# Attention projections of a decoder layer: queries, and the local group's keys, in plain fp32 on unsplit weight chunks

## The chip, the cores and the metric

The kernel runs on 8 cores of one Trainium2 chip. There is no traffic between the cores: each core computes 64 of the 512 output tokens. The metric is the device time in microseconds of the slowest core.

## The reference

One post-norm decoder layer on x of shape (1, 512, 1024), all in fp32: dilated sliding-window attention, a LayerNorm, a gated feed-forward part with a causal convolution of width 3, and a second LayerNorm. What matters here is the attention:

```python
qkv = (h @ w_in).reshape(B_, S_, N_GROUPS, 3, HEADS_PER_GROUP, HEAD_DIM)   # 3 groups, 8 heads of 128
q = rotary(qkv[:, :, :, 0], cos, sin) * (HEAD_DIM ** -0.5)
k = rotary(qkv[:, :, :, 1], cos, sin)
v = qkv[:, :, :, 2]
for g, (window, dilation) in enumerate(((128, 1), (512, 4), (2048, 16))):
    o, lse = dilated_window_group(q[:, :, g], k[:, :, g], v[:, :, g], window, dilation)
    ...
w = jax.nn.softmax(jnp.stack(lses, axis=0), axis=0)
o = jnp.sum(w[..., None] * jnp.stack(outs, axis=0), axis=0)
return o.reshape(B_, S_, ATTN_OUT_WIDTH).astype(h.dtype) @ w_out
```

`rotary` multiplies by cosines and adds the swapped halves of the head multiplied by sines. Group 0 is the local one: a query sees the 128 positions before it. Groups 1 and 2 see every 4th and every 16th position of the whole sequence.

## The kernel before, in words

**Rows and windows.** A core has 68 query rows: its own 64 tokens and the 4 before them (the halo, for the convolution later on). For the local group it needs the keys of a window of 196 tokens: those 68 and the 128 before. For the other two groups it computes the keys of all 512 tokens, in an order by residue mod 4.

**Split products.** A product in high precision is made of three matmuls on `float32r` operands: ScalarE copies an fp32 tile into an fp32r tile (`high_half`, L696, into `wh`), VectorE subtracts that from the original (`low_half`, L842, into `wl`), and `three` (L386 to L395) does high x high (L392), high x low (L393) and low x high (L394) for each of the 8 slices of 128 of the model dimension. The feed-forward part instead multiplies plain fp32 operands with one matmul (`up_own` L616, `up_edge` L631, `down` L656); the trace has two records for each of these plain matmuls. `up_own` alternates between the two halves of the output partitions with stationary tiles 64 wide, and `up_edge` between four quarters, 32 wide.

**Steps of the first stage.** A step is a pair of heads p and a group g (`STEP`, L47, 12 of them). Here three local steps come first, then the six steps of groups 1 and 2 of pairs 0 to 2, then the three steps of pair 3, so that the fourth local step is step 9. Each step takes two 1 MB weight chunks (128 x 2048 fp32): chunk 2i for queries, chunk 2i+1 for keys. TensorE runs for each i: `project_q(i)` (68 rows stationary, 256 weight columns moving, 24 matmuls), `project_k(i, 0)` (head 0 of the pair: weights stationary, 196 or 512 tokens moving, 24 matmuls), `turn_q(i)` (two transposes of the rotated queries, L445), `scores(i-1)` (L460 local, L464 else), `turn_probs` for a pair whose three groups are done (`MERGE_AT`), and `project_k(i, 1)`.

**The way of the queries.** VectorE rotates them in row layout straight from PSUM (`rope_q`, L867 to L869, into `qrot`, with the table `rowtab`), GpSimd adds the two terms (`add_q`, L1048), TensorE turns them (L445), and ScalarE stores them in the padded layout `qpad` (`store_q`, L726), from which `scores` reads. The way of the keys: VectorE multiplies (`rope_k`, L883 to L885), GpSimd adds (`add_k`, L1053). `mask` (L895, L897) adds the mask and takes the row maximum; `exps` (L734) is the softmax's exponential on ScalarE.

**Order on the engines.** Every engine's order is written out by hand. In loop i VectorE does `rope_k(i-1, 1)`, the merge of a pair, `rope_q(i)`, `low` of two chunks, `rope_k(i, 0)` and `mask(i-1)`; ScalarE does the merge weights, `high` of two chunks, `store_q(i)`, `exps(i-1)`; GpSimd does `add_k(i-1, 1)`, `add_q(i)`, `add_k(i, 0)`. The split of the whole sequence x (`high_inputs` on ScalarE, L717, `low_inputs` on GpSimd, L1059) is done once, in the loop before the first step that needs it. SyncE issues all weight loads in the order of the chunks (`load_chunk`, L326 to L344), each after its raw slot has come free: `RAW_A` = 3 slots in the first stage, free when the chunk's low part is made. Beside them are three slots of `wh` and `wl` (`SPLITS`).

**What comes behind.** After step 11 there is a short chain (last scores, softmax, merge, turn), then 24 value steps (`weigh_inputs`, `values` L542 to L544), the output projection (L577), the first LayerNorm, and 11 rounds of the feed-forward part. The chunks from V0 on use the raw slots that come free, 19 in all.

## Time and profile before

| what | value |
|---|---|
| median of 2 timed runs | 397.27 us (390.54 to 404.0) |
| the profiled execution's own time | 377.75 us |
| its span, core 1, the slowest | 375.4 us |
| spans of the 8 cores | 369.9 to 375.4 us |
| first stage, to the last key product | about 193.7 us |
| last scores to the first whole value step | about 193.7 to 204.6 us |
| value steps, output projection, first LayerNorm | about 204.6 to 290 us |
| feed-forward part and end | about 290 to 375.4 us |

The span is the time from the first to the last instruction of one core in the profiled execution. The execution's own time is 2.35 us more. All durations in this text come from this one execution, which is shorter than the timed runs; a saving worked out from it is therefore set against 377.75 us, and only the ratio is carried to the median.

### The profile page before, as it was taken

The page shows a single profiled execution, that of the slowest core. Times are in us where ns is not written, and L with a number is a line of the kernel's source. Part 1 is how long each engine was busy: PE and PEld are TensorE (multiplying, and loading weights), DVE is VectorE, ACT ScalarE, POOL GpSimd, SP SyncE. Part 2 cuts the span into 40 slices and gives each one's busy share as a digit, 9 for nine tenths or more (in the row PEclk, how much of TensorE's full clock was granted, in tenths as well). Part 3 has the DMA queues.
Part 4 walks back from the last instruction along what each step waited for, and adds up shares of the span by engine and source line. Part 5 has one row for each costly group of instructions (what it writes and reads, how often), then busy time and mean ns, then how long its engine had stood idle before and what let it go on. Part 6 is the DMA issues. An engine that isn't in the chain of part 4 may idle for free.

```text
span 375.4 us, 6573 instructions; the slowest of 8 cores (369.9 to 375.4 us)
## 1 busy us (share of the span) xinstructions
PE 334.3 (89%) x2764; PEld 270.2 (72%) x2764; DVE 229.9 (61%) x380; ACT 141.6 (38%) x234; POOL 78.8 (21%) x54
## 2 busy tenths in 40 slices
PE   0775989999999999699976999999999999999992
PEld 0675978877878788598764889999866665656550
DVE  1658499867598598767764336999987031312333
ACT  2453635514155153242414145888870231211110
POOL 0007455446125432621610000000031000000001
PEclk9998889999999999879995799999999999999998
DMA  7979925995415607516009999986689999999601
GB/s 147 352 227 321 300 108 203 281 328 206 174 51 175 223 2 224 167 58 225 0 27 310 326 339 346 354 313 225 210 202 327 335 331 337 351 336 342 271 2 28
DMA packets 12973, 85.25 MB, mean 227 GB/s; under 512 B 1664, under 2 KB 2116, under 8 KB 3344
## 3 DMA queue, kind: packets, MB, share of 16 engines
q1 hardware_dynamic: 12400, 83.62, 67.2%
q0 software_dynamic: 384, 1.08, 1.5%
q8 instruction: 22, 0.36, 0.4%
q10 hardware_dynamic: 160, 0.13, 0.1%
q14 instruction: 7, 0.06, 0.1%
HBM read 84.57 MB, written 0.26 MB: 226 GB/s over the span
## 4 chain that ended last, share of the span: by engine, by line
PE 52%; issue 23%; POOL 9%; DVE 7%; DMA 5%; ACT 2%; SPq 0%; POOLq 0%; DVEq 0%; ACTq 0%
PE bank L392 9%; PE bank L394 9%; PE bank L393 9%; POOL qrot L1048 7%; DMA raw_a<-in_w_qk 5%; PE bank L525 4%; PE bank L542 3%; PE bank L543 3%; PE bank L544 3%; PE bank L577 3%; DVE wl L842 3%; PE bank L489 2%; PE bank L490 2%; POOL krot L1053 2%; PE bank L464 1%
## 5 line engine op out<-in xcount | busy, mean ns | idle before, releaser
L842 DVE TENSOR_TENSOR wl<-raw_a,wh 128x1024 fp32r<-128x1024 f32 x60 | 76.9, 1336 | 13.1 <-ACT wh L696 8.8
L696 ACT ACTIVATE wh<-raw_a 128x1024 fp32r<-128x1024 f32 x58 | 57.4, 1048 | 18.7 <-DMA raw_a<-in_w_qk 14.0
L392 PE MATMUL bank<-xth,wh 128*128 128x512 f32 x128 | 50.9, 397 | 0.0
L394 PE MATMUL bank<-xth,wl 128*128 128x512 f32 x128 | 50.0, 391 | 0.0
L393 PE MATMUL bank<-xtl,wh 128*128 128x512 f32 x128 | 50.0, 390 | 0.0
L1053 POOL TENSOR_TENSOR krot<-krot 128x512 f32<-128x512 f32 (+1 forms) x23 | 29.4, 1278 | 89.7 <-DVE krot L885 89.7
L392 PE MATMUL bank<-wh,xwh 128*68 128x256 f32 x96 | 29.0, 302 | 14.3 <-DVE wl L842 14.3
L1048 POOL TENSOR_TENSOR qrot<-qrot 68x256 f32<-68x256 f32 x12 | 34.1, 2845 | 28.5 <-DVE qrot L869 28.5
L542 PE MATMUL bank<-wh,yh 128*68 128x128 f32 x192 | 39.3, 239 | 0.8 <-DVE yl L959 0.7
L1001 DVE TENSOR_SCALAR cv<-bank,convp 128x64 f32<-128x64 f32 x22 | 6.5, 340 | 50.8 <-PE bank L645 50.8
L543 PE MATMUL bank<-wl,yh 128*68 128x128 f32 x192 | 36.7, 225 | 0.0
L544 PE MATMUL bank<-wh,yl 128*68 128x128 f32 x192 | 36.6, 225 | 0.0
L959 DVE TENSOR_TENSOR yl<-bank,yh 128x544 fp32r<-128x544 f32 x24 | 24.5, 1020 | 17.5 <-ACT yh L783 17.5
L783 ACT ACTIVATE yh<-bank 128x544 fp32r<-128x544 f32 x24 | 24.0, 1000 | 24.1 <-PE bank L544 22.3
L734 ACT ACTIVATE p<-p,stats 128x128 f32<-128x128 f32 (+1 forms) x24 | 9.9, 414 | 54.3 <-DVE stats L897 54.3
L616 PE MATMUL bank<-raw_b,x1t 128*64 128x256 f32 x240 | 29.1, 380 | 0.0
L393 PE MATMUL bank<-wl,xwh 128*68 128x256 f32 x96 | 28.9, 301 | 0.0
L394 PE MATMUL bank<-wh,xwl 128*68 128x256 f32 x96 | 28.8, 300 | 0.0
L392 PEld LDWEIGHTS bank<-xth,wh 128*128 128x128 f32 x128 | 24.1, 188 | 5.6 <-issue 0.8
L542 PEld LDWEIGHTS bank<-wh,yh 128*68 128x68 f32 x192 | 27.0, 141 | 1.4 <-DVE yl L959 1.1
L394 PEld LDWEIGHTS bank<-xth,wl 128*128 128x128 f32 x128 | 24.0, 188 | 5.1
L543 PEld LDWEIGHTS bank<-wl,yh 128*68 128x68 f32 x192 | 27.0, 141 | 0.5
(140 smaller groups left out, 646.1 us busy)
## 6 DMA issues: line engine op xcount, KB each, us to landing
raw_a<-in_w_qk SPq DMA_DIRECT2D x23, 1024.0 KB, 7.0
raw_b<-in_w_up SPq DMA_DIRECT2D x15, 1024.0 KB, 15.4
raw_b<-in_w_v SPq DMA_DIRECT2D x9, 1024.0 KB, 13.2
raw_b<-in_w_down SPq DMA_DIRECT2D x5, 1024.0 KB, 20.7
raw_c<-in_w_up SPq DMA_DIRECT2D x4, 1024.0 KB, 17.0
raw_a<-in_w_v SPq DMA_DIRECT2D x3, 1024.0 KB, 6.4
raw_a<-in_w_out SPq DMA_DIRECT2D x3, 1024.0 KB, 27.6
raw_a<-in_w_up SPq DMA_DIRECT2D x3, 1024.0 KB, 10.2
```

Of the source, the lines that this page charges most:

```text
L392: mm(o, sh, mh, start=i == 0, stop=False)
L393: mm(o, sh, ml, start=False, stop=False)
L394: last = mm(o, sl, mh, start=False, stop=i == n - 1)
L542: mm(o, a[:, h, :], h3[:, es_], start=s == 0 and h % 4 == 0, stop=False, skip_group_check=True)
L543: mm(o, a[:, h, :], l3[:, es_], start=False, stop=False, skip_group_check=True)
L544: last = mm(o, b[:, h, :], h3[:, es_], start=False, stop=s == V_STEPS - 1, skip_group_check=True)
L616: last = mm(bank[a * OWN:(a + 1) * OWN, UP_BANK + c % 2, 0:CW], x1t[:, k, :], w[a][:, k, :], start=k == 0, stop=k == KT - 1, skip_group_ch ...
L696: act_(wh[n % SPLITS][:, hs], raw(n)[:, hs], ACT.Copy).then_inc(high_ready, 1)
L842: tt(wl[n % SPLITS][:, hs], raw(n)[:, hs], wh[n % SPLITS][:, hs].bitcast(F32), ALU.subtract).then_inc(low_ready, 1)
L959: tt(place(yl[s % 2][:, :, :]), src, place(yh[s % 2][:, :, :].bitcast(F32)), ALU.subtract).then_inc(y_low, 1)
L1048: add(qrot[:, i % 2, 0, :], qrot[:, i % 2, 0, :], qrot[:, i % 2, 1, :], ALU.add).then_inc(q_rotated, 1)
L1053: add(krot[:, hh, 0, 0:w], krot[:, hh, 0, 0:w], krot[:, hh, 1, 0:w], ALU.add).then_inc(k_rotated, 1)
```

## The change

- All query products, and the key products of the four local steps, are done in plain fp32 on the raw chunk, one matmul where there were three, and these 16 chunks are no longer split by ScalarE and VectorE. Key products of groups 1 and 2 stay as they are.
- A query product is cut: 64 own rows by 128 weight columns for each of the two heads, written to the two halves of the output partitions, and then a tile of 32 rows (the halo and 28 more) by 128 columns in four quarters, two over each half of the model dimension. The quarters are added up in the turn.
- Queries are copied from PSUM by ScalarE (`copy_q`), turned by TensorE (one transpose, and one matmul with a table of 8 columns for the halo), then rotated by VectorE, added by GpSimd straight into `qpad`. `store_q` and `rowtab` are gone.
- Four local steps come first, then the eight of groups 1 and 2.
- Four raw slots in the first stage (`RAW_A` 4, `RAW_B` 9); a slot is free when the query or key product that reads it is done, or, for a split chunk, when its low part is made. The two halves of x in the sequence load stand between later chunks.
- The window of x is loaded to its own tile and not split. `low_inputs` moves from GpSimd to VectorE. VectorE's loop is now `rope_k(i-1, 1)`, merge, `rope_k(i, 0)`, `rope_q(i)`, `mask(i-1)`, `low_inputs`, and `low` of one chunk.

```diff
-STEP = [(p, 0) for p in range(3)] + [(p, g) for p in range(3) for g in (1, 2)] + [(3, g) for g in range(G)]
+STEP = [(p, 0) for p in range(PAIRS)] + [(p, g) for p in range(PAIRS) for g in (1, 2)]
-RAW_A, RAW_B = 3, 10
+RAW_A, RAW_B = 4, 9
+SPLIT = [2 * i + 1 for i, (_, g) in enumerate(STEP) if g] + list(range(V0, UP0))
+SPLIT_AT = {n: a for a, n in enumerate(SPLIT)}
...
+                elif before in SPLIT_AT:
+
+                    sp.wait_ge(low_ready, 2 * SPLIT_AT[before] + 2)
                 elif before is not None:
-
-                    sp.wait_ge(low_ready, 2 * before + 2)
+                    i, keys = before // 2, before % 2
+                    sp.wait_ge(k_ready if keys else q_ready, 2 * i + 2 if keys else i + 1)
...
-            sp.dma_start(rowtab[:, :, :], row_tab).then_inc(tab_loaded, 16)
             sp.dma_start(coretab[:, :], core_tab).then_inc(tab_loaded, 16)
             sp.dma_start(ident[:, :], ident_in).then_inc(ident_loaded, 16)
-            load_chunk(2)
-            load_chunk(3)
-            for n in range(4, XT_AT):
+            for n in range(2, XT_AT):
                 load_chunk(n)
             for half in range(2):
                 sp.dma_start(xnat[:, 2 * half:2 * half + 2, :], xt[:, 2 * half:2 * half + 2, :]).then_inc(xt_loaded[half], 16)
-            load_chunk(XT_AT)
+                load_chunk(XT_AT + half)
+            load_chunk(XT_AT + 2)
+            load_chunk(XT_AT + 3)
...
+            def project_q(i):
+                n = 2 * i
+                if i >= 1:
+                    pe.wait_ge(q_copied, i)
+                    loaded(n)
+                w = cols(raw(n))
+                for k in range(KT):
+                    if i == 0 and k % 4 == 0:
+                        pe.wait_ge(xw_loaded if k else xw_half, 16)
+                        pe.wait_ge(raw_in[0] if k else first_half, 16)
+                    for hh in range(2):
+                        mm(bank[hh * OWN:(hh + 1) * OWN, Q_BANK, 0:E], xw[:, k, 0:OWN], w[:, k, hh * E:(hh + 1) * E],
+                           start=k == 0, stop=k == KT - 1, skip_group_check=True)
+                for a in range(KT // 2):
+                    for q in range(4):
+                        k, hh = (q % 2) * (KT // 2) + a, q // 2
+                        last = mm(bank[32 * q:32 * q + 32, Q_BANK, E:2 * E], xw[:, k, OWN:OWN + 32], w[:, k, hh * E:(hh + 1) * E],
+                                  start=a == 0, stop=a == KT // 2 - 1, skip_group_check=True)
                 last.then_inc(q_ready, 1)
...
+                cs = slice(hh * E, (hh + 1) * E)
+                if g == 0:
+                    if hh == 0:
+                        loaded(n)
+                    w = cols(raw(n))
+                    for k in range(KT):
+                        last = mm(bank[:, K_BANK + hh, 0:WIN], w[:, k, cs], xw[:, k, :], start=k == 0, stop=k == KT - 1)
+                    last.then_inc(k_ready, 1)
+                    return
...
             def turn_q(i):
-                pe.wait_ge(q_rotated, i + 1)
+                pe.wait_ge(q_copied, i + 1)
                 if i == 0:
                     pe.wait_ge(ident_loaded, 16)
+                    pe.wait_ge(tab_loaded, 16)
                 else:
-                    pe.wait_ge(q_stored, i)
-                for hh in range(2):
-                    last = nc.tensor.transpose(bank[:, QT_BANK, hh * ROWS:(hh + 1) * ROWS],
-                                               qrot[:, i % 2, 0, hh * E:(hh + 1) * E], ident[0:ROWS, 0:ROWS])
-                last.then_inc(q_turned, 1)
+                    pe.wait_ge(q_terms, i)
+                qt = bank[:, QT_BANK, 0:2 * ROWS].rearrange("p (h n) -> p h n", h=2)
+                nc.tensor.transpose(qt[:, :, 0:OWN], qrow[:, i % 2, 0:E], ident[:, :])
+                mm(qt[:, :, OWN:], qrow[:, i % 2, E:], coretab[:, T_TURN:].rearrange("p (h n) -> p h n", h=2),
+                   start=True, stop=True, skip_group_check=True).then_inc(q_turned, 1)
...
+            def copy_q(i):
+                sc.wait_ge(q_ready, i + 1)
                 if i >= 2:
-                    sc.wait_ge(s_ready, i - 1)
-                act_(qpad[:, i % 2, :, :, 0:J], bank[:, QT_BANK, 0:2 * ROWS].rearrange("p (h j r) -> p h r j", h=2, r=RES),
-                     ACT.Copy).then_inc(q_stored, 1)
+                    sc.wait_ge(q_turned, i - 1)
+                act_(qrow[:, i % 2, :], bank[:, Q_BANK, 0:CW], ACT.Copy).then_inc(q_copied, 1)
...
+                copy_q(i)
+                if i == FIRST_KEYS - 2:
+                    high_inputs(0)
                 if i == FIRST_KEYS - 1:
-                    high_inputs(0)
                     high_inputs(1)
-                if i >= 1:
-                    high(2 * i + 2)
-                high(2 * i + 3)
-                store_q(i)
+                if i + 1 >= FIRST_KEYS and i + 1 < STEPS:
+                    high(2 * i + 3)
...
             def rope_q(i):
+                dv.wait_ge(q_turned, i + 1)
                 if i >= 2:
+                    dv.wait_ge(q_stored, i - 1)
+                qt = bank[:, QT_BANK, 0:2 * ROWS].rearrange("p (h n) -> p h n", h=2)
+                cos, sin = (coretab[:, t:t + ROWS].rearrange("p (o n) -> p o n", o=1) for t in (T_COS, T_SIN))
+                by_cos, swapped = qterm[:, i % 2, 0, :, :], qterm[:, i % 2, 1, :, :]
+                tt(by_cos, qt, cos.broadcast_to([P, 2, ROWS]), ALU.mult)
+                tt(swapped[HALF:], qt[0:HALF], sin[0:HALF].broadcast_to([HALF, 2, ROWS]), ALU.mult)
+                tt(swapped[0:HALF], qt[HALF:], sin[HALF:].broadcast_to([HALF, 2, ROWS]), ALU.mult).then_inc(q_terms, 1)
...
+                if i == STEPS - 1:
+                    low(V0)
+                    low(V0 + 1)
+                rope_k(i, 0)
                 rope_q(i)
-                low(2 * i + 2)
-                low(2 * i + 3)
-                rope_k(i, 0)
                 if i >= 1:
                     mask(i - 1)
+                if i == FIRST_KEYS - 2:
+                    low_inputs(0)
+                    low_inputs(1)
+                if i == FIRST_KEYS - 1:
+                    low_inputs(2)
+                    low_inputs(3)
+                if i + 1 >= FIRST_KEYS and i + 1 < STEPS:
+                    low(2 * i + 3)
...
             def add_q(i):
                 pool.wait_ge(q_terms, i + 1)
-                add(qrot[:, i % 2, 0, :], qrot[:, i % 2, 0, :], qrot[:, i % 2, 1, :], ALU.add).then_inc(q_rotated, 1)
...
+                if i >= 2:
+                    pool.wait_ge(s_ready, i - 1)
+                add(qpad[:, i % 2, :, :, 0:J].rearrange("p h r j -> p h j r"), qterm[:, i % 2, 0, :, :].rearrange("p h (j r) -> p h j r", r=RES),
+                    qterm[:, i % 2, 1, :, :].rearrange("p h (j r) -> p h j r", r=RES), ALU.add).then_inc(q_stored, 1)
```

## Rows read from the trace of the kernel before

**Rows 1.** The page, busy time: engine, us, share of the span, instructions.

```profile
PE 334.3 (89%) x2764; PEld 270.2 (72%) x2764; DVE 229.9 (61%) x380; ACT 141.6 (38%) x234; POOL 78.8 (21%) x54
```

**Rows 2.** Busy time by windows, engines in turn, then TensorE's clock, DMA share, GB/s.

```profile
57.60:147.00 89.40, 87.76 (x521) 72.87 (x521) 70.94 (x112) 33.49 (x68) 37.92 (x20) 1.00 0.57 183
147.00:162.00 15.00, 11.63 (x91) 11.07 (x89) 9.35 (x15) 5.46 (x11) 6.92 (x3) 0.82 0.53 181
162.00:193.70 31.70, 31.16 (x178) 26.54 (x178) 23.24 (x40) 11.52 (x23) 11.19 (x6) 0.98 0.18 67
```

**Rows 3.** Who waited for whom: us in total, times, longest.

```profile
PE bank L392 <- DVE wl L842: 14.6, 4, 11.4
...
PEld bank L445 <- POOL qrot L1048: 11.5, 8, 3.5
```

**Rows 4.** Timeline of TensorE in the first stage: start, duration, instruction, idle before.

```profile
57.56 0.56 PE L392 MATMUL bank<-xth,wh 128*128 128x512 f32 x1
...
156.02 0.34 PE L445 MATMUL bank<-ident,qrot 68*128 68x68 f32 x2 [3.37 <-POOL qrot L1048]
...
193.71 0.62 PE L489 MATMUL bank<-pt_back,xback 128*128 128x272 f32 x2
```

**Rows 5.** The chain of waits: start, us, what.

```profile
61.55 0.23 PE bank L393
...
63.50 0.71 PE bank L460 x4
...
69.80 0.12 PE bank L393
...
73.42 5.05 POOL qrot L1048
...
78.85 0.57 PE bank L464 x16
```

**Rows 6.** Timeline of ScalarE at the start: idle before ends as a load lands.

```profile
8.96 1.06 ACT L709 ACTIVATE wh<-raw_a 128x1024 fp32r<-128x1024 f32 x1 [3.76 <-DMA raw_a<-in_w_qk]
...
11.77 1.06 ACT L709 ACTIVATE wh<-raw_a 128x1024 fp32r<-128x1024 f32 x1 [0.34 <-DMA raw_a<-in_w_qk]
14.86 2.00 ACT L696 ACTIVATE wh<-raw_a 128x1024 fp32r<-128x1024 f32 x2 [2.03 <-DMA raw_a<-in_w_qk]
21.60 2.01 ACT L696 ACTIVATE wh<-raw_a 128x1024 fp32r<-128x1024 f32 x2 [4.74 <-DMA raw_a<-in_w_qk]
24.89 2.01 ACT L696 ACTIVATE wh<-raw_a 128x1024 fp32r<-128x1024 f32 x2 [1.28 <-DMA raw_a<-in_w_qk]
```

**Rows 7.** Timeline of TensorE, local keys, one k slice (three matmuls) apart.

```profile
17.65 0.27 PE L392 MATMUL bank<-xwh,wh 128*128 128x196 f32 x1
...
17.98 0.27 PE L392 MATMUL bank<-xwh,wh 128*128 128x196 f32 x1
```

**Rows 8.** Timeline of TensorE, feed-forward part: plain fp32 in column tiles, one round.

```profile
326.43 1.08 PE L631 MATMUL bank<-raw_c,x1h 128*32 128x128 f32 x32
...
329.21 3.62 PE L616 MATMUL bank<-raw_c,x1t 128*64 128x256 f32 x32
```

**Rows 9.** Timeline of TensorE, value steps: two neighbours with 128 moving columns.

```profile
238.71 0.23 PE L544 MATMUL bank<-wh,yl 128*68 128x128 f32 x1
238.77 0.22 PE L542 MATMUL bank<-wh,yh 128*68 128x128 f32 x1
```

**Rows 10.** Timeline of GpSimd: a query add with VectorE's low parts not running.

```profile
19.19 0.73 POOL L1048 TENSOR_TENSOR qrot<-qrot 68x256 f32<-68x256 f32 x1 [18.31 <-DVE qrot L869]
```

**Rows 11.** Groups by shape: count, busy us, mean ns, idle before and its releasers.

```profile
L842 DVE TENSOR_TENSOR wl<-raw_a,wh 128x1024 fp32r<-128x1024 f32 x60 | 76.9, 1336 | 13.1 <-ACT wh L696 8.8 <-ACT wh L709 4.3
...
L1059 POOL TENSOR_TENSOR xtl<-xnat,xth 128x1024 fp32r<-128x1024 f32 x4 | 9.5, 2394 | 0.0
...
L883 DVE TENSOR_TENSOR krot<-bank,coretab 128x196 f32<-128x196 f32 x8 | 2.9, 358 | 9.4 <-PE bank L394 4.5 <-PE bank L460 3.1 <-PE bank L464 1.8
...
L895 DVE SCALAR_TENSOR_TENSOR p<-bank,coretab 128x392 f32<-128x392 f32 x4 | 2.3, 566 | 0.1
```

More of the change, by code:

```diff
@@ L53 @@
 V0 = QK_CHUNKS
[L54 removed]
+XT_AT, MISC_AT = 6, 14
 V_STEPS = G * KT
@@ L163, in core_tables @@
             pick[32 * q + t, q // 2, t] = 0.0 if core == 0 else 1.0
-    parts = [np.vstack([c, c]), np.vstack([s, -s]), *masks, pick.reshape(P, 2 * (CONV - 1))]
+    turn = np.zeros((P, 2, HALO))
+    for q in range(4):
+        for t in range(HALO):
+            turn[32 * q + t, q // 2, t] = 1.0
+    parts = [np.vstack([c, c]), np.vstack([s, -s]), *masks, pick.reshape(P, 2 * (CONV - 1)), turn.reshape(P, 2 * HALO)]
     return np.concatenate(parts, axis=1).astype(np.float32)
@@ L363, in _ @@
                 sp.dma_start(xnat[:, 2 * half:2 * half + 2, :], xt[:, 2 * half:2 * half + 2, :]).then_inc(xt_loaded[half], 16)
-            load_chunk(XT_AT)
+                load_chunk(XT_AT + half)
+            load_chunk(XT_AT + 2)
+            load_chunk(XT_AT + 3)
             sp.dma_start(keytab[:, :, :], key_tab).then_inc(key_tab_loaded, 16)
-            for n in range(XT_AT + 1, MISC_AT):
+            for n in range(XT_AT + 4, MISC_AT):
                 load_chunk(n)
@@ L397, in chunk_half, with split, loaded @@
             def chunk_half(n):
-                return lambda half: pe.wait_ge(low_ready, 2 * n + half + 1)
+                return lambda half: pe.wait_ge(low_ready, 2 * SPLIT_AT[n] + half + 1)
+            def split(n):
+                return wh[SPLIT_AT[n] % SPLITS][:, :], wl[SPLIT_AT[n] % SPLITS][:, :]
+            def loaded(n):
+                pe.wait_ge(raw_in[raw_slot(n)], 16 * RAW_PLAN[n][1])
             def project_q(i):
                 n = 2 * i
-                if i == 0:
-                    def ready(half):
-                        pe.wait_ge(xw_low, half + 1)
-                        chunk_half(n)(half)
-                else:
-                    ready = chunk_half(n)
-                    pe.wait_ge(q_terms, i)
-                h3, l3 = cols(wh[n % SPLITS][:, :]), cols(wl[n % SPLITS][:, :])
-                last = three(bank[0:ROWS, Q_BANK, 0:CW],
-                             [((xwh[:, k, 0:ROWS], xwl[:, k, 0:ROWS]), (h3[:, k, :], l3[:, k, :])) for k in range(KT)], ready)
+                if i >= 1:
[10 more added lines that the diff above has]
+                for a in range(KT // 2):
+                    for q in range(4):
+                        k, hh = (q % 2) * (KT // 2) + a, q // 2
+                        last = mm(bank[32 * q:32 * q + 32, Q_BANK, E:2 * E], xw[:, k, OWN:OWN + 32], w[:, k, hh * E:(hh + 1) * E],
+                                  start=a == 0, stop=a == KT // 2 - 1, skip_group_check=True)
                 last.then_inc(q_ready, 1)
@@ L535, in values @@
                 pe.wait_ge(y_low, s + 1)
-                pe.wait_ge(low_ready, 2 * n + s % 2 + 1)
-                h3, l3 = rows(wh[n % SPLITS][:, :])[:, s % 2, :], rows(wl[n % SPLITS][:, :])[:, s % 2, :]
+                chunk_half(n)(s % 2)
+                h3, l3 = (rows(t)[:, s % 2, :] for t in split(n))
                 a, b = yh[s % 2], yl[s % 2]
@@ L572, in _ @@
                     pe.wait_ge(o_low, h // 4 + 1)
-                pe.wait_ge(low_ready, 2 * n + h % 2 + 1)
-                w_h, w_l = rows(wh[n % SPLITS][:, :])[:, h % 2, :], rows(wl[n % SPLITS][:, :])[:, h % 2, :]
+                chunk_half(n)(h % 2)
+                w_h, w_l = (rows(t)[:, h % 2, :] for t in split(n))
                 def product(st, w, half):
@@ L600, in _ @@
                 turn_rows(XT_BANK, x1, half, x1_turned)
-            def loaded(n):
-                pe.wait_ge(raw_in[raw_slot(n)], 16 * RAW_PLAN[n][1])
             def up_own(c):
@@ L700, in high @@
                 high_half(n, 1)
-            half_chunk = CHUNK // 2
-            for half in range(2):
-                ks = slice(4 * half, 4 * half + 4)
-                sc.wait_ge(xw_loaded if half else xw_half, 16)
-                act_(xwh[:, ks, :], p0[:, ks, :], ACT.Copy).then_inc(xw_high, 1)
-                sc.wait_ge(raw_in[0] if half else first_half, 16)
-                hs = slice(half * half_chunk, (half + 1) * half_chunk)
-                act_(wh[0][:, hs], raw(0)[:, hs], ACT.Copy).then_inc(high_ready, 1)
-            high(1)
-            high(2)
             def high_inputs(half):
@@ L1053, in add_k @@
                 add(krot[:, hh, 0, 0:w], krot[:, hh, 0, 0:w], krot[:, hh, 1, 0:w], ALU.add).then_inc(k_rotated, 1)
-            def low_inputs(a):
-                ks = slice(2 * a, 2 * a + 2)
-                pool.wait_ge(xt_high, a + 1)
-                add(xtl[:, ks, :], xnat[:, a, :].rearrange("p (k n) -> p k n", n=S), xth[:, ks, :].bitcast(F32),
-                    ALU.subtract).then_inc(xt_low, 1)
             nc.gpsimd.memset(small[:, 15:16], -0.5).then_inc(exponent, 1)
```

97 lines of the change are left out of this document (38 added, 59 removed).

## The prediction

> **What bounds the kernel now.** I read the page first: TensorE is busy 89% of the span, VectorE 61%, ScalarE 38% [rows 1]. A number that high says that only two things can pay: fewer TensorE microseconds, or the gaps between them. The windows of the first stage show where gaps are [rows 2]: in the 89.4 us from 57.6 to 147 TensorE is idle 1.6 us; in the 15 us from 147 to 162, which hold the fourth local step (step 9), it is idle 3.4 us and its granted clock is 0.82; from 162 to 193.7 it is idle 0.5 us at clock 0.98. The list of waits names two releasers: the low parts of VectorE (14.6 us in 4 waits, 11.4 of them the start of the kernel) and GpSimd's query add (11.5 us of the weight-load queue in 8 waits) [rows 3]. The timeline puts the largest add wait, 3.37 us, in the middle of step 9 [rows 4], and the chain shows why it is long: the add takes 5.05 us [rows 5] where the same instruction took 0.73 us at 19.19 [rows 10]; the long one starts with four low parts of VectorE queued beside it. In a global step that add hides under 5.5 us of key product, in a local step (2.7 us) it can't.
>
> **The change, term by term. The products themselves.** Split key product, local: three matmuls are 0.33 us apart [rows 7], 8 slices, 2.65 us a head. Plain: 8 matmuls, 16 records. The local scores are the same shape (128 x 128 by 196, plain), 4 records in 0.71 us [rows 5], 0.178 us each, so 2.8 us. Nearly nothing: +0.2 us a head, and that has no effect on the eight global steps.
>
> Query product before: 24 matmuls 0.12 us apart (the piece at 69.80 [rows 5]), 2.8 us. After: 16 matmuls of 64 columns wide weights by 128, 32 records, and 16 of 32 wide by 128. The second kind is `up_edge` exactly: 32 records in 1.08 us [rows 8]. The first kind is `up_own` with half the moving columns: 32 records take 3.62 us there with 256 [rows 8]. If the columns set it, 1.8 us; if something fixed per record does (the weight load), 3.6 us. Value steps, with 128 columns, run 0.06 us apart [rows 9], which gives 32 x 0.06 = 1.95 us. I take 2.0, as that row has the same moving width. Sum 3.1 us against 2.8: +0.3 us a step, bounds +0.1 and +1.9.
>
> The Trainium skill, "TensorE: Matmul & The Clock Gate", Part 3, says that a weight load overlaps running matmuls only when the row group differs. All tiles here use all rows, so by that rule every load would lie bare. It gives a load of 64 columns some 53 ns; with that added to each record, an estimate, the query product would be near 5 us. The next sentence on rows does not lean on it: 32 records of `up_edge` in 1.08 us are 0.034 us apart, which leaves little room for a bare load each [rows 8]. What bare loads would cost by rows is a rival below.
>
> **The front of the kernel.** The first matmul no longer waits for high and low. The half chunks land at 8.96 and 11.77, chunk 1 at 14.86, chunk 2 at 21.60, chunk 3 at 24.89 [rows 6]; after that I count 3.3 us for each MB (the last two landings). Query 0: first half from 9.0, second from 11.8; the engine runs at its half rate here, so I let the product end at 15.4. Keys 0: 2.8, turn 0.4 (an estimate: two small instructions, less than the 0.71 of four score records [rows 5]), 2.8, so 21.4. Query 1 waits for chunk 2: 21.6 to 24.7. Step 1 goes on with chunk 3 at 24.9: 2.8 + turn 0.4 + scores 0.7 + 2.8, to 31.6. Step 2 is 3.1 + 6.7 = 9.8: 41.4. Chunks 4 and 5, half of x, chunk 6, half of x and chunk 7 are 6 MB behind chunk 3 and so land by 24.9 + 6 x 3.3 = 44.7; step 3 wants chunk 7 at 44.5. It loses 0.2 and ends at 51.4; query 4 ends at 54.5.
>
> **The one new wait I expect.** Keys 4 need the low part of chunk 9 and of x. VectorE works in order: scores(2) are done at 41.4 + 3.3 + 3.9 = 48.6; then `rope_k(3,0)` 3 x 0.36 = 1.1, `rope_q` 1.0, `mask` 2 x 0.57 = 1.1, `low_inputs` 2 x 1.34 (priced as L842) = 2.7, first half of `low` 1.3 [rows 11]: 55.8. So the first global key product starts at 55.8, 1.3 us after it could. Queued behind that low part are `rope_k(3,1)` and so scores(3), which come only after 5.5 us of key product: covered. The same instruction started at 57.56 before [rows 4], with three local steps done, not four.
>
> **The global steps.** From 57.56 to 193.71 [rows 4] are 136.2 us, of which 15.1 are step 9 (147.0 to 162.1) and 121.0 the global ones. In the new order step 9 is gone from here. Of the 121.0: seven query products at +0.3 = +2.1; the add waits are gone, -2.2 (the idle time of the two long windows); the clock's 0.98 over 31.7 us gives back 0.6 [rows 2]. So 120.3. The turn now waits for ScalarE's copy of the query product alone (under 1 us), beneath 5.5 us of keys. The rotation comes later in VectorE's queue, and the add behind it, but scores(i) are wanted only after the query and first key product of step i+1, over 8 us later; even a 5.05 us add fits. The low part of the next key chunk is last in VectorE's loop: counted from the start of a global step, scores are done at 3.1 + 5.5 + 0.9 = 9.5, then 2.1 + 1.0 + 0.9 + 2 x 1.34 = 6.7, so 16.2, and it is wanted at 14.9 + 3.1 = 18.0. Slack 1.8 us: none lost, but it is thin.
>
> End of the last key product: 55.8 + 120.3 = 176.1, against 193.71: 17.6 us earlier. After the 1.3 us wait I allow 0.6 us of half rate, since each of the longer gaps seen is followed by some (step 9: clock 0.82 [rows 2]). Saving 17.0 us.
>
> **Behind it.** The short chain, value steps, output and feed-forward part have the same instructions. One more value chunk can be loaded early; the loads run at a DMA share of 0.18 from 162 to 193.7 [rows 2], so the first stage has room even when it is 17 us shorter. Removing 32 ScalarE copies and 32 VectorE subtractions (32 x 1.34 = 43 us [rows 11]) is worth nothing by itself, as VectorE is busy 71 of 89 us there but hidden [rows 2]. Dropping the split of the window (4 instructions) is in the front already. `low_inputs` leaving GpSimd (2.39 us each [rows 11]) costs VectorE the 2.7 us counted.
>
> **Sum.** Span 375.4 - 17.0 = 358.4; own time 377.75 - 17.0 = 360.75; ratio 0.955. The timed median is 397.27, 5% above the profiled execution, so the forecast is 397.27 x 0.955 = 379.4 us. The timed runs alone lie from 390.54 to 404.0; that spread, and that the changed kernel may well be timed near its own profiled time, goes into the range.
>
> **Rivals.**
> - *VectorE is late in each global step.* For: the slack is 1.8 us, and the low parts stand at the end of VectorE's queue, where each delay ahead of them adds up. If each low part costs 1 us more and the chain slips 1 us, seven steps wait 0.5 to 1.5 us and each wait brings some half rate: 7 x 2 = 14 us. Saving 3: 0.99, 394 us, no change that can be told. Against: VectorE loses more than half its low parts, 4 to 2 a step.
> - *Loads set the spacing.* The 64 wide tiles run at 0.113 us as in `up_own`: 3.6 + 1.1 = 4.7 us, +1.9 over 12 steps less 3.6 counted = 19 us. Saving about -2: ratio 1.00, 398 us. Against: 0.06 us in rows 9. The skill's rule above leads to this or a little more.
> - *Slower: column tiles do not run side by side when the moving operand is 128 wide.* Place: `project_q`. Then both kinds go at 0.113 a record, 64 x 0.113 = 7.2 us, +4.4 a step, 12 steps = 53 us, less 3.6 counted: 32 us slower, ratio 1.09, 431 us. It decides from a query product of 3.1 + 17/12 = 4.5 us on. Against: `up_edge` in this very kernel.
> - *Given back later*: the feed-forward part becomes bound by loads. After 176 there are about 45 MB to load; at 3.1 to 3.3 us each, 149 us at most, 325, while the feed-forward part ends about 354. Little for it; it would cost a few us.
>
> **Chances.** Forecast and its neighbourhood (saving 11 to 22 us) 0.72; late VectorE 0.10; loads 0.07; slower 0.04; part of it given back later or to the clock, saving 3 to 10, 0.07. A measurement of this kernel can tell about 2% from no change. Faster by over 2%: 0.80 (the forecast and the better part of the last); within 2%: 0.14; slower: 0.06. Range: a saving of 22 us at the ratio gives 374, at the profiled execution's own time 356; the no-change cases lie at 394. I leave out the slower one and most of the equal ones: 358 to 392.
>
> **What would show it.** First matmul near 9 us; first 512-wide key product near 56 with four local steps before it; 32 + 32 query records in about 3.1 us; no wait of the turn on GpSimd; last key product near 176; the same 182 us from there to the end. It is wrong if query records are 0.1 us apart, if L392-type products wait on `wl` in each global step, if chunk loads are late in the local steps by more than 1 us each, or if the part behind the first stage is longer than before.

## The result and the profile after

The changed kernel takes **372.04 us** (median of 11 executions, 371.17 to 372.92); the kernel before took 395.93 us beside it (median of 10, 376.17 to 417.54). Set against the fast executions of the kernel before alone, which are at 376 to 377 us and lose nothing to the low clock described below, the ratio is **0.989, interval [0.985, 0.994]**: a gain of 1.1%, where 4.5% was forecast, and less than the 2% that can be told from no change. Median over median would be 0.940, because most executions of the kernel before lose 10 us or more to a lower TensorE clock on some cores. That lower clock turns out to be the subject of this case.

The spans and clocks of the cores come first. This is the changed kernel's view by core, from first to last instruction, with the mean granted clock:

```profile
core 0: 356.4 us, clock 0.979
core 1: 355.8 us, clock 0.979
core 2: 355.3 us, clock 0.979
core 3: 355.8 us, clock 0.979
core 4: 369.4 us, clock 0.934
core 5: 368.7 us, clock 0.935
core 6: 356.7 us, clock 0.975
core 7: 355.2 us, clock 0.979
```

Six cores are at 355 to 357 us, below the forecast span of 358.4. Cores 4 and 5 need 13 us more, at a lower clock. The time of a run is that of its slowest core. Of the 14 executions of this kernel on record, 13 have at least one such pair (0-1, 2-3, 4-5 or 6-7, always both of its cores; which pair, and how many, changes) at 368 to 371 us and a mean clock of 0.93; the one without took 358.85 us, which is 0.950 of the 377.75 of the profiled execution before.

**The first stage** went almost as forecast. (All lines are of the profiled execution.) TensorE's timeline on core 0 (start, duration, instruction, idle before and what ended it):

```profile
8.90 1.98 PE L422 MATMUL bank<-raw_a,xw 128*64 128x128 f32 x16 [8.90 <-DMA raw_a<-in_w_qk]
...
31.93 1.97 PE L422 MATMUL bank<-raw_a,xw 128*64 128x128 f32 x32
33.83 1.08 PE L427 MATMUL bank<-raw_a,xw 128*32 128x128 f32 x32
34.84 2.92 PE L443 MATMUL bank<-xw,raw_a 128*128 128x196 f32 x16
...
45.30 2.89 PE L443 MATMUL bank<-xw,raw_a 128*128 128x196 f32 x16 [0.98 <-DMA raw_a<-in_w_qk]
...
56.05 0.47 PE L394 MATMUL bank<-xth,wh 128*128 128x512 f32 x1 [1.30 <-issue]
...
175.97 0.62 PE L513 MATMUL bank<-pt_back,xback 128*128 128x272 f32 x2
...
267.43 3.73 PE L621 MATMUL bank<-ident 128*128 128x128 f32 x32
272.19 0.47 PE L585 MATMUL bank<-ident,x 68*128 68x68 f32 x4 [1.02 <-DVE x L1010]
```

A query product is 32 records in 1.90 us and 32 in 1.0, so 2.9 us (forecast 3.1, before 2.8); a local key head 2.9 (2.8). The first global key product starts at 56.05 after an idle time of exactly 1.30 (forecast 55.8 after 1.3, for 57.56 in [rows 4]). The trace names no releaser for that wait. VectorE's row shows it all the same: the first of these two low parts ends at about 55.9.

```profile
54.73 2.35 DVE L851 TENSOR_TENSOR wl<-raw_a,wh 128x1024 fp32r<-128x1024 f32 x2
```

Another loss in front of it is the wait for a weight chunk at 45.30, 0.98 us where 0.2 was forecast. The instruction that stood at 193.71 in [rows 4] starts at 175.97 (forecast 176.1).

The windows of core 0 answer to [rows 2] (busy time of PE, PEld, DVE, ACT, POOL, then TensorE's clock, DMA share, GB/s). Their stretches are the global steps, the short chain, the value steps up to the feed-forward part, and that part:

```profile
57.00:176.50 119.50, 119.50 (x996) 97.60 (x996) 76.23 (x138) 29.64 (x69) 23.54 (x24) 1.00 0.50 167
176.50:187.70 11.20, 5.09 (x32) 3.22 (x31) 6.05 (x17) 3.94 (x16) 0.00 (x0) 0.69 0.79 243
...
273.20:356.40 83.20, 75.66 (x838) 44.48 (x836) 21.79 (x86) 13.55 (x38) 1.01 (x1) 0.97 0.77 259
```

TensorE is idle for none of the 119.5 us; the 1.6 + 3.4 + 0.5 us of [rows 2] are gone, and no wait of the turn names GpSimd. The same last stretch on core 4:

```profile
273.20:356.40 83.20, 83.20 (x808) 48.33 (x804) 16.51 (x70) 11.28 (x34) 0.00 (x0) 0.82 0.74 250
```

The 13 us are here. The view of one tile, the moving operand of the up products (count, ns min/median/max, first and last start), shows how long the part is. The first line is core 1 of the kernel before, the second core 0 of the changed kernel, the third its core 4, each in its own fence:

```profile
L616 PE MATMUL bank<-raw_b,x1t x240: 379/379/430, 292.2 to 359.7; 128*64 128x256 f32 x120
```

```profile
L638 PE MATMUL bank<-raw_b,x1t x208: 379/379/431, 273.2 to 340.8; 128*64 128x256 f32 x104
```

```profile
L638 PE MATMUL bank<-raw_b,x1t x208: 379/437/487, 272.0 to 352.6; 128*64 128x256 f32 x104
```

From the first to the last start that is 67.5 us before, and 67.6 us against 80.6 after. TensorE alone on core 4 in three windows (busy time, clock, DMA share, GB/s):

```profile
280.00:300.00 20.00, 20.00 (x204) 0.81 1.01 337
300.00:320.00 20.00, 20.00 (x182) 0.81 0.98 339
340.00:345.00 5.00, 5.00 (x38) 0.81 0.00 0
```

The clock stands at 0.81 whatever the loads do: at 340 us nothing is being loaded any more. A granted 0.81 is neither of the two levels, 2.4 and 1.2 GHz (1.00 and 0.50 in these rows), and these rows do not show what it is made of. Core 0 has 1.00 from 280 to 320 with the same loads at 334 to 337 GB/s. Slow loads, which my rival "given back later" named, are therefore not the cause.

### The profile page after: what moved, and what is told of

Same layout as the page of the kernel before. It is cut to its first block, busy times and chain, and to the rows that moved or that the text cites. A ratio compares the mean times of both kernels' runs of the same rounds, so it can differ in the third digit from the quotient of the medians.

```text
span 369.4 us, 7355 instructions; the slowest of 8 cores (355.2 to 369.4 us)
## 1 busy us (share of the span) xinstructions
PE 341.9 (93%) x3192; PEld 266.6 (72%) x3192; DVE 189.6 (51%) x350; ACT 108.0 (29%) x200; POOL 35.8 (10%) x50
## 4 chain that ended last, share of the span: by engine, by line
PE 65%; issue 27%; DMA 3%; DVE 2%; ACT 1%; SPq 0%; POOLq 0%; POOL 0%; DVEq 0%; ACTq 0%
PE bank L394 9%; PE bank L396 8%; PE bank L395 8%; PE bank L422 6%; PE bank L443 6%; PE bank L550 4%; PE bank L427 4%; PE bank L567 3%; PE bank L569 3%; PE bank L568 3%; PE bank L602 3%; DMA raw_a<-in_w_qk 3%; PE bank L513 2%; PE bank L514 2%; PE bank L488 1%
## 5 line engine op out<-in xcount | busy, mean ns | idle before, releaser
L1078 POOL TENSOR_TENSOR krot<-krot 128x512 f32<-128x512 f32 (+1 forms) x23 | 24.2, 1051 | 142.3 <-DVE krot L895 142.3
L851 DVE TENSOR_TENSOR wl<-raw_a,wh 128x1024 fp32r<-128x1024 f32 x30 | 35.2, 1220 | 2.8 <-ACT wh L716 2.8
L422 PE MATMUL bank<-raw_a,xw 128*64 128x128 f32 x384 | 25.6, 288 | 10.0 <-DMA raw_a<-in_w_qk 10.0
L638 PE MATMUL bank<-raw_b,x1t 128*64 128x256 f32 x208 | 34.4, 433 | 0.0
L422 PEld LDWEIGHTS bank<-raw_a,xw 128*64 128x64 f32 x384 | 22.2, 144 | 13.8 <-issue 13.8
L716 ACT ACTIVATE wh<-raw_a 128x1024 fp32r<-128x1024 f32 x30 | 29.8, 1049 | 6.4 <-DMA raw_a<-in_w_qk 6.4
L893 DVE TENSOR_TENSOR krot<-bank,keytab 128x512 f32<-128x512 f32 x16 | 11.0, 687 | 39.1 <-PE bank L488 34.3
L638 PEld LDWEIGHTS bank<-raw_b,x1t 128*64 128x64 f32 x208 | 20.1, 155 | 11.5 <-issue 3.4
## 6 DMA issues: line engine op xcount, KB each, us to landing
raw_c<-in_w_up SPq DMA_DIRECT2D x4, 1024.0 KB, 16.8
```

The source lines that it names most:

```text
L422: mm(bank[hh * OWN:(hh + 1) * OWN, Q_BANK, 0:E], xw[:, k, 0:OWN], w[:, k, hh * E:(hh + 1) * E], start=k == 0, stop=k == KT - 1, skip_group ...
L638: last = mm(bank[a * OWN:(a + 1) * OWN, UP_BANK + c % 2, 0:CW], x1t[:, k, :], w[a][:, k, :], start=k == 0, stop=k == KT - 1, skip_group_ch ...
L716: act_(wh[a % SPLITS][:, hs], raw(n)[:, hs], ACT.Copy).then_inc(high_ready, 1)
L851: tt(wl[a % SPLITS][:, hs], raw(n)[:, hs], wh[a % SPLITS][:, hs].bitcast(F32), ALU.subtract).then_inc(low_ready, 1)
L1078: add(krot[:, hh, 0, 0:w], krot[:, hh, 0, 0:w], krot[:, hh, 1, 0:w], ALU.add).then_inc(k_rotated, 1)
```

## The experiments

**1. Undo one part: the order; and that part alone.** `e1_old_order` is the changed kernel with the old list of steps:

```diff
-STEP = [(p, 0) for p in range(PAIRS)] + [(p, g) for p in range(PAIRS) for g in (1, 2)]
+STEP = [(p, 0) for p in range(3)] + [(p, g) for p in range(3) for g in (1, 2)] + [(3, g) for g in range(G)]
...
-                if i + 1 >= FIRST_KEYS and i + 1 < STEPS:
+                if i + 1 < STEPS and STEP[i + 1][1]:
```

> The change with its step order undone: the fourth local step back at place 9. Theory P (the saving is the add wait and the split wait gone, the order is worth little beside them): the long wait in step 9 stays away, as the turn waits for ScalarE's copy alone, so the undisturbed cores have a span of 356 to 360 us, at most 4 us above the 356 of the changed kernel. Rival (the order itself carries the saving): 362 us or more on the undisturbed cores. For the clock: if the low clock of the feed-forward part (0.81 on some pair of cores) hangs on how evenly the cores run up to it, it stays here, as nothing makes the cores uneven: some pair 13 to 14 us longer than the rest.

Measured: 393.74 us (392.78 to 394.12, 6 executions). The undisturbed cores need 354.5 to 357.6 us, the same as in the changed kernel, so on them the order is worth nothing that I can tell. But every execution has pairs at 390 to 392, which the changed kernel has never. Windows of this kernel, TensorE alone, core 0 first and core 2 in the next fence:

```profile
60.00:190.00 130.00, 130.00 (x1010) 0.81 0.43 153
...
305.00:380.00 75.00, 75.00 (x688) 0.81 0.65 225
```

```profile
60.00:170.00 110.00, 110.00 (x998) 1.00 0.49 170
...
285.00:340.00 55.00, 55.00 (x616) 1.00 0.92 318
```

Core 0 is at 0.81 twice: through the global steps, and again in the feed-forward part. Between them lies the idle stretch of the short chain, and after it the clock is 1.00. The fall in the feed-forward part costs some 14 us (370 against 356), the one in the first stage some 20 more (391), and they add up.

The idle stretch is not what ends a low clock in general. Here is core 4 of `e5_late_small` (part 3 below) in the steps of the first stage, with 0.2 us of idle time in the first window and none from there to the end of the second:

```profile
30.00:190.00 160.00, 159.80 (x1244) 0.81 0.61 186
...
196.00:204.00 8.00, 8.00 (x56) 1.00 0.80 262
```

There the clock rose while TensorE was busy. The other way round, core 2 of `e4_before_locals_first` (next) was still at 0.81 behind its short chain:

```profile
222.00:234.00 12.00, 12.00 (x97) 0.81 1.01 335
```

`e4_before_locals_first` is the kernel before with the new list of steps and nothing else:

> The kernel before with one thing of the change: four local steps first. Theory P: the query add's long wait (3.4 us, and the half clock behind it) only moves from step 9 to the front, where loads and splits bind; undisturbed span 368 to 375 us against 370 to 375. Rival (the order carries the saving): 362 us or less. For the clock: the per-core clocks of the kernel before in its timed runs (390 to 417 us) show whether it has the same fall in the feed-forward part.

Measured: 391.35 us (375.06 to 404.66, 6). Undisturbed cores 366 to 374 us, where the kernel before has mostly 370 to 375 beside it: 1 to 3 us at best. Pairs at 385 to 390 and 402 remain. The trace shows where the rest of the gain lies: on core 1 the first global key product starts at 65.8 us and the last at 184.8, 119.0 us apart, as on core 1 of the changed kernel (55.0 to 174.2, 119.2 apart). The eight global steps take the same time in both, and the changed kernel gains in the four local ones.

**2. Take the filler matmuls away.** Both kernels have 32 records of filler (`KEEP_WARM = 16`) ahead of the feed-forward part. They end 1.02 us before the small turns that precede its first product can start, as the last line of the timeline above shows. `e3_nowarm` has `KEEP_WARM = 0`:

> The changed kernel without the 16 filler matmuls (32 records) ahead of the feed-forward part. TensorE then idles some 7 us there, so its clock should be low when the part starts and cost 1 to 3 us on every core. Theory A (the start of the part at full clock on cores in step sets the fall off): the 0.81 may not come, and the slowest core would be at 358 to 360 us, 12 us better than the changed kernel. Rival (load or history alone): the pair at 0.81 stays and the time is 372 to 375 us.

Measured: 360.51 us (360.3 to 379.84, 4). The cores are at 355 to 359 us and a mean clock of 0.967 to 0.976; one execution had two pairs at 378 and 0.90. Because this was far better than the changed kernel, it was measured again, as `e6_nowarm_5`, beside a longer filler (`e7_warm28`, `KEEP_WARM = 28`) and the changed kernel itself (`e8_after_again`):

```diff
-KEEP_WARM = 16
+KEEP_WARM = 0
```

> No filler matmuls, more rounds, beside the changed kernel on the same chip. Theory S (a pair that steps up together from rest to full clock and full activity): with the clock at its lower level as the part begins, most executions are free of 0.81: median 360 to 361 us, a few per cent below the changed kernel's 372. Rival (the first look was luck): median 372 or more, as often as the changed kernel.

> 28 filler matmuls for 16, which close the gap of some 3 us ahead of the feed-forward part, with light work at full clock. Theory S in the form that the gap of idleness at full clock is what the pair steps up from: without the gap no step, median near 359 to 361. Rival (what counts is the heaviness of the part at full clock, gap or not; the filler uses as much as it bridges): the pair at 0.81 stays, median 372.

> The changed kernel again, for the comparison on this chip: median 372, nearly every execution with one pair of cores or more at a clock of 0.93 over the span, all others at 354 to 357 us.

| filler | time, us | executions | spans of all cores | pair at 368 us or more |
|---|---|---|---|---|
| 16 (e8) | 372.57 (371.67 to 373.02) | 7 | 354 to 371 | 7 of 7 |
| 0 (e6) | 360.71 (359.86 to 361.38) | 6 | 356 to 360 | 0 of 6 |
| 28 (e7) | 360.42 (358.87 to 360.84) | 6 | 356 to 359 | 0 of 6 |

Same instructions otherwise, same chip, and 12 us. The timelines of core 0 at that place: e6 without filler, then e7:

```profile
272.52 1.38 PE L585 MATMUL bank<-ident,x 68*128 68x68 f32 x8 [4.58 <-DVE x L1010]
```

```profile
266.71 6.41 PE L621 MATMUL bank<-ident 128*128 128x128 f32 x56
272.96 0.66 PE L585 MATMUL bank<-ident,x 68*128 68x68 f32 x8
```

Without filler the part begins after 4.58 us of idle, at a low clock (0.83 from 270 to 290 us), and then runs at 1.00. With 28 it begins with no idle time before the small products, at full clock, but later by about 1 us. With 16 it begins at full clock after 1.02 us of idle, and that is the case in which a pair falls. But the gap is not enough. In the profiled execution of the kernel before every core kept 1.00 through the feed-forward part, and it has the same fillers and the same gap (core 1):

```profile
291.11 0.46 PE L560 MATMUL bank<-ident,x 68*128 68x68 f32 x4 [1.02 <-DVE x L991]
```

**3. Change when the cores start.** My theory was that power or current is counted over a time since the start. `e2_late_start` puts two chained loads of 2 MB ahead of everything, `e5_late_small` six of 64 KB:

```diff
+            for k in range(2):
+                sp.dma_start(xnat[:, :, :], xnat_in).then_inc(delay, 16)
+                sp.wait_ge(delay, 16 * (k + 1))
```

> The changed kernel with two 2 MB loads ahead of everything, each waited for (some 15 to 20 us in which no engine works). Theory H (the clock falls in the feed-forward part because the stages before it ran without the rest that the kernel before had; it is a matter of how much was done in how long): a rest at the start moves the whole program and may delay or remove the 0.81. Theory A (it is set off by what happens when the feed-forward part starts, whatever the time since the start): the pair at 0.81 stays, from 3 to 4 us after its first up product, and the spans are those of the changed kernel plus the delay, 373 and 387 us.

> The same rest ahead of the program as in the late start, but made of six chained 64 KB loads, over which two cores don't compete, so that the two cores of a pair stay in step (the late start had left them 5 to 7 us apart in every execution, and had no 0.81). Theory H (a rest at the start takes the fall away): no core at 0.81, all spans about 368. Theory S (the fall comes when the two cores of a pair go into a heavy stretch together): one pair or more at 0.81 in the feed-forward part again, 13 to 14 us longer than its neighbours, in most executions.

Late start: 376.75 us (375.96 to 377.3, 4). No core fell in any of them. The view by core, four of eight:

```profile
core 0: 374.6 us, clock 0.976
core 1: 368.3 us, clock 0.977
core 2: 373.3 us, clock 0.980
core 3: 368.3 us, clock 0.977
```

The spans of the two cores of a pair are now 5 to 7 us apart, and 4 to 8 in the other executions. With the small loads they stay together, and pairs fall again, at 393.08 us (371.49 to 406.19, 4):

```profile
core 0: 401.5 us, clock 0.870
core 1: 399.9 us, clock 0.871
core 2: 380.5 us, clock 0.937
core 3: 380.9 us, clock 0.932
```

So a later start does not protect by itself, and the theory of a history since the start falls. What visibly distinguishes the two is how far apart the cores of a pair are. I compared the start of the first up product, each from its core's own first instruction, in the profiled executions of the changed kernel, e8, e1 and e5: the nine fallen pairs are 0.1 to 1.4 us apart, the seven others 0.7 to 2.6, those of the late start 5.1 to 7.0, and the pairs of the kernel before 5.1, 1.0, 1.8 and 2.3 with none fallen. The two groups overlap, and such times leave out how far apart the cores begin. In the profiled executions of the changed kernel with 0, 22 or 28 fillers pairs 0.9 us apart and less did not fall. Being in step is at most one of two conditions.

**4. The kernel before without its add wait.** `e9_before_dve_add` moves the add of the rotation, which GpSimd does in 5.05 us in [rows 5], to VectorE:

```diff
+                dv.wait_ge(q_terms, i + 1)
+                tt(qrot[:, i % 2, 0, :], qrot[:, i % 2, 0, :], qrot[:, i % 2, 1, :], ALU.add).then_inc(q_rotated, 1)
...
-                add_q(i)
```

> The kernel before, with the query add on VectorE right behind the rotation (0.3 us there) in place of GpSimd. It has nothing else of the change. Theory P (the add wait and the half clock behind it are the larger part of what the change saves on undisturbed cores): those cores come from 370 to 375 us down by 8 to 12, to 360 to 366. Rival (the wait is replaced by the next one, on scores or on low parts): less than 4 us, 368 or more. For the pairs at 0.81 no change is expected from it.

Measured: 394.08 us (381.15 to 395.87, 5), yet undisturbed cores come to 357.7 to 362 us, 13 us below the 370 to 375 of the kernel before. By stage (medians over the cores that are undisturbed there, in the profiled executions) the first global key product starts at 52.0 us for 56.0, and the last at 177.7 for 190.5: 4 us are gained before the first and 9 us between the two. The group of the add, core 2:

```profile
L871 DVE TENSOR_TENSOR qrot<-qrot 68x256 f32<-68x256 f32 x12 | 5.5, 455 | 0.4
```

0.455 us in place of 5.05 or 0.73. The windows that had 1.6 and 3.4 us of idle time in [rows 2], core 2, TensorE alone:

```profile
57.60:147.00 89.40, 89.40 (x579) 1.00 0.53 176
147.00:162.00 15.00, 15.00 (x89) 1.00 0.61 212
```

Undisturbed cores have a mean span of 372.5 us in the kernel before, 359.8 here and 355.7 in the changed kernel. Moving the add alone thus carries 12.7 of 16.8 us, about three quarters, and the other parts of the change together make the last 4. Pairs fall in the feed-forward part here too (core 0 at 0.81 from 285 to 360 us), without one new product and in the old order.

**5. Do the filler and the order mend each other?** `e10_old_warm28` is e1 with `KEEP_WARM = 28`. `e11_old_warm28_fill` adds seven fillers ahead of the first global key product. `e12_late_small_warm28` is e5 with 28, and `e14_before_dve_add_warm28` is e9 with 28.

> The change with the step order undone, and 28 filler matmuls. The feed-forward part should be free of 0.81, the first stage not: pairs at 356 to 358 and pairs at 376 to 379, none at 391. Theory O (the order keeps the first stage at full clock): median 377 to 380. If the median is 360 the order has no part in it.

Measured: 381.57 us (361.11 to 382.74, 4). The fall in the feed-forward part is gone, the one in the first stage stays in 3 of 4, with pairs at 379 to 381. The traced pairs have a mean clock of 0.90 and are at 0.81 in the first stage alone. So each kind of fall leaves a mark in span and mean clock that can be read without a trace: 13 to 14 us more and 0.93 for the feed-forward part, some 21 us more and 0.90 for the first stage, 35 us more and 0.86 for both.

> As the one before, and 7 filler matmuls ahead of the first key product of groups 1 and 2, which close the gap of 1.3 us there. If what sets the fall off is a step up from a gap in any place (Theory S): no pair at 0.81 in the first stage either, median 360. Rival (the gap is nothing, the filler at the feed-forward part works otherwise): median 377 to 380 as without the filler.

Measured: 372.91 us (362.29 to 415.95, 4): two executions without a fall, one with pairs at 380, one with pairs at 409 to 414. I had expected no low pair if closing the gap is enough; the fillers leave no idle time ahead of the first global key product, and two of four executions have low pairs, so it is not. How much it does, four executions don't tell. `e1_old_order` had spoken against that gap already. On its core 6 the clock is low in the local query product, before the gap and the first global key product at 45.54:

```profile
43.00:44.00 1.00, 1.00 (x30) 0.81 0.84 279
```

> The kernel with six chained small loads ahead (which had pairs at 0.81 in both the first stage and the feed-forward part), with 28 filler matmuls. Theory S: no fall in the feed-forward part in any pair, though they are in step; the first stage still falls in some pairs: spans of 366 to 369 and of 386 to 392, none above 395. Rival: spans of 380 and 400 us stay.

Measured: 371.98 us (371.2 to 416.03, 4): three executions with no fallen pair (365 to 370 us), one with pairs at 397 and 414. Of e5's four, one had no fallen pair.

> The kernel before with the query add on VectorE and 28 filler matmuls: split products, old order and three raw slots kept. Theory C (the plain products and the order are worth little on an undisturbed core, and the falls in the two stages are separate): clean cores 359 to 362, no fall in the feed-forward part, falls in the first stage stay: pairs at 377 to 380, median 379 to 383. Rival (the split products hold the pairs in the low clock by themselves and the fall in the feed-forward part comes back): spans of 372 or of 391 to 394.

Measured: 380.8 us (380.7 to 398.34, 4). In the profiled execution cores 0 and 1 fell in the feed-forward part in spite of 28 fillers, and in a second one the same pair has the mark of it (373 us, 0.93); the fourth, with a pair at 396, can't be read. Core 0, the filler and then the clock:

```profile
268.80 6.41 PE L596 MATMUL bank<-ident 128*128 128x128 f32 x56
275.05 0.66 PE L560 MATMUL bank<-ident,x 68*128 68x68 f32 x8
```

```profile
290.00:340.00 50.00, 50.00 (x464) 0.81 0.89 311
```

No idle time stands ahead of the small turns. So a fall can come without the gap, as it can stay away with it.

**6. Close the gap exactly.** `e13_warm22` has `KEEP_WARM = 22`, six fillers more for the 1.02 us:

> The changed kernel with 22 filler matmuls for 16: they end about as the first LayerNorm does, and leave nothing of the 1.0 us of idleness. Theory S (the idle gap before the heavy stretch is what counts): free of 0.81 as with 28, median 357.5 to 360, and the undisturbed cores not the 1 us longer that 28 fillers cost. Rival (the amount of filler or the later start counts): some pairs still at 0.81, median 372.

Measured: **358.57 us** (357.94 to 398.01, 4), ratio to the kernel before 0.952 [0.948, 0.956]. Its timeline on core 0:

```profile
267.06 5.07 PE L621 MATMUL bank<-ident 128*128 128x128 f32 x44
271.97 0.97 PE L585 MATMUL bank<-ident,x 68*128 68x68 f32 x8
272.91 0.40 PE L638 MATMUL bank<-raw_a,x1t 128*64 128x256 f32 x1
```

There is no idle time and nothing starts late. Three executions have all cores at 353 to 357 us; the fourth had pairs at 396 and 376, and no trace. The pair at 376 has the clock of a fall in the first stage, 0.91. It is the version with the lowest median, 13.5 us below the changed kernel by one constant (measured on another chip), but four executions don't say how rare the bad one is.

## Why the prediction was wrong

The forecast was a ratio of 0.955 and 379.4 us; measured were 0.989 and 372.04 us. Point by point:

- *Products, front, the one new wait, global steps*: right, each within a microsecond. The end of the last key product was forecast for 176.1 and came at 175.97. The 0.6 us of half rate that I allowed behind the 1.3 us wait did not come, as the clock stayed at 1.00 there. The slowest undisturbed core fell from 375.4 to 356.7 us, 18.7 us, where I had 17.0, and the one undisturbed execution has the ratio 0.950. VectorE was never late, and the loads of the column tiles did not set the pace: 32 records of 64 columns wide weights took 1.90 us, 0.06 each, as the row of the value steps had it [rows 9]. The bare weight loads of the rule that the prediction quotes from the Trainium skill, and its estimate of near 5 us, are not what the trace shows: a query product took 2.9 us.
- *The add waits*: my term was too small. I priced their idle time, 3.4 us in step 9 and 2.2 elsewhere, and 0.6 of clock; e9 shows 13 us for moving the add alone, 4 of them before the first global key product, where I had looked for no add wait. Idle time seen in the list of a window is less than the whole: a wait also delays what stands behind it, and a lower clock follows it (0.82 in step 9 [rows 2]). How much of the 13 us each of these makes was not measured. That the total came out near 17 all the same was partly luck, because I took the rest off the new order, which e1 and e4 show to be worth 0 to 3 us.
- *The mechanism of the long add*: the row is 5.05 us beside VectorE's low parts against 0.73 without [rows 5, 10]. The Trainium skill, "SBUF — State Buffer", section "Who interferes with whom", says that VectorE and GpSimd share a port pair under an exclusive lock, and the trace agrees with that. e9, where the add takes 0.455 us on VectorE itself, agrees too.
- *Behind it*: this is the step that failed. I wrote that the short chain, value steps, output and feed-forward part "have the same instructions" and would take the same 182 us. The instructions are the same, and on an undisturbed core so is the time: from the first up product to the end core 1 before and core 0 after both take 83.2 us. Core 4 after takes 97.4. On at least one pair in 13 of 14 executions (one read from a trace, the others from spans and mean clocks) the clock in the feed-forward part is 0.81 where it was 1.00 on every core of the profiled execution before, and its up products take 80.6 us for 67.6. I had read the clock there as a property of the instructions. It belongs to the execution.
- *The rivals*: "given back later" had the right place and the wrong cause. I named loads, priced it at a few us, and gave it 0.07 together with the clock; it was the clock, at 13 us. Its saving of 3 to 10 us is where the slowest core's lies, 375.4 less 369.4.
- *The base*: I applied the ratio to a median of two runs, 397.27, though I had seen that it lay 5% above the profiled execution. That distance is fallen pairs. Of the 32 timed executions of the kernel before that were taken beside the experiments only 4 have no fallen pair, and about 24 have a pair with the mark of a fall in the feed-forward part (384 to 388 us at a clock near 0.92, or 398 us and more at 0.88 or less, which is both falls). None of these was traced, so this rests on spans and mean clocks; but by it the kernel before loses that clock about as a rule too, and the profiled execution that I summed from is one of the few that don't. Fallen pairs in the first stage are what the changed kernel no longer has: none in its 14 executions and none in the 7 of e8. So the forecast in microseconds came out 7 us too high while its ratio came out too low, and that it lies within 2% of the measured median is luck.

**What is shown and what is open.** Shown: the lost 13 us are a granted clock of 0.81 on both cores of a pair in the feed-forward part; it stays when the loads have ended; in the changed kernel the number of fillers changes how often it comes (20 of 21 executions with 16, at most 1 of 10 with 0, none of 6 with 28; the one with 0, that of e3 with two pairs at 378 and a clock of 0.90, has the mark of a fall in the first stage and no trace); and the same fall comes in the first stage with the old order. Not shown: why another number of fillers helps. That the pair enters the heavy part together, at full clock, after about 1 us of idle describes the changed kernel only. The profiled execution before had such a gap and pairs 1.0 and 1.8 us apart and did not fall, and e14 fell without the gap, so the cause is open. Open, too, are what couples the two cores of a pair, and which part of the change frees the first stage. The old order brings the fall back (e1, e10), but so does the slightly later start with the new order (e5), and one execution each of e3 and e13, in the new order, has its mark.

## What to carry to other kernels

Read spans and granted clock of every core, in several executions, before a ratio is applied to a median; a few cores may hold the whole difference. A stage that a change leaves alone may run at another clock from one execution to the next, so "same instructions, same time" needs the clock row beside it, and from more than one execution. Filler matmuls have a length to be tuned, and both the gap they leave and the work they delay can be read in the timeline: here 28 in place of 16 gave 3.3% on the same chip, and 22 had the lowest median. That held for the changed kernel; `e14_before_dve_add_warm28` fell with 28.

## What the runs showed of the hardware that was not expected

- A granted clock of 0.81 held steady through 130 us of TensorE that was never idle (e1, 60 to 190 us), and was 1.00 again behind the short chain's idle stretch. On core 4 of e5 it rose to 1.00 between 190 and 196 us with TensorE busy throughout, and on core 2 of e4 it was still 0.81 behind the idle stretch, so idle time is neither needed nor enough to end it. Within one execution other pairs ran the same instructions at 1.00.
- Both cores of a pair fell together in every execution; which pair changed from one execution to the next.
- Plain fp32 key products cost nearly the same as the split ones at 196 columns: 2.9 us for a head of 16 records against 2.65 for 24 matmuls. What the split had cost was VectorE's time, and beside it GpSimd's add: 5.05 us next to four low parts of VectorE, 0.73 without them [rows 5, 10].
